# A two-layer trunk on eight cores: cross scores and spatial products of the first layer in another order

### What is the reference?

```python
def gmlp_spatial_gating(z_in, ln_g, ln_b, w_s, b_s):          # layer 0
    z = gelu(z_in)
    u, v = z[..., :768], layer_norm(z[..., 768:], ln_g, ln_b)
    # blocks of 128 positions, 4 groups of 192 channels, w masked by 64-chunks
    sv = einsum('gts,bnsgc->bntgc', w, v) + b_s
    return u * sv

def memory_cross_attention(xq, mem, ln_mem, w_mem_kv, q_norm, k_norm):   # 4 heads of 64
    q = rms_norm(xq, q_norm)
    kv = rms_norm(mem, ln_mem) @ w_mem_kv
    k, v = rms_norm(kv[..., :256], k_norm), kv[..., 256:]
    return softmax(q @ k.T * 64 ** -0.5) @ v

for i in range(2):
    proj = rms_norm(x, ln_mix[i]) @ w_in[i]
    tok = gmlp_spatial_gating(...) if i == 0 else swa_gqa_sinks(...)
    cross = memory_cross_attention(...)
    x = x + concatenate([tok, cross]) @ w_out[i]
    h = rms_norm(x, ln_mlp[i])
    x = x + square(relu(h @ w_up[i])) @ w_down[i]             # 1024 -> 4096 -> 1024
```

### What does the change do?

It reorders work of the first layer and leaves the arithmetic as it is. On TensorE the cross scores come ahead of both spatial products, and the transposes GT_0 behind both. On VectorE the keys are scaled (`mem_keys`) ahead of the rest of the LayerNorm, the maxima ahead of the gates, and the second gate ahead of the low part of GT_0. On ScalarE the exponentials come ahead of the high part of GT_0, with one activation added that loads their table early, and one weight split (OUT0_1.1) comes after them.

```diff
--- before.py
+++ after.py
@@ -131,7 +131,7 @@
     panel("P3", range(1), N // 2, 4, end=False)
     order += ["XQT", "KT0_0", "KT0_1"]
     panel("P3", range(1, 2), N // 2, 4)
-    order += ["SV_0", "XS_0", "XS_1", "GT_0", "SV_1"]
+    order += ["XS_0", "XS_1", "SV_0", "SV_1", "GT_0"]
     for i, after in ((0, ["GT_1", "XPT_0", "XPT_1"]), (1, ["XO"]), (2, []), (3, [])):
         for h in range(2):
             panel(f"OUT0_{h}", [i], end=i == 3)
@@ -712,7 +712,8 @@
             release(act.activation(qT0[0:HD, :], ready("XQT", True)[0:HD, :], ACT.Copy), "XQT")
             splits.through("OUT0_0.0")
             release(act.activation(u0[:, N:], ready("P3", True)[:, 0:TOK - N], ACT.Gelu, scale=r_bc), "P3")
-            splits.through("OUT0_1.1")
+            act.activation(ms, ones[:], ACT.Exp)
+            splits.through("OUT0_1.0")
 
             def cross_exp(name, h0, n):
                 b = ready(name, True)
@@ -729,9 +730,9 @@
                                                                   tiles.stop - tiles.start),
                                ACT.Copy).then_inc(mix_hi_done, 1)
 
-            mix_part("GT_0", slice(0, 3), P, mix_hi)
             for i in range(2):
                 cross_exp(f"XS_{i}", 2 * i, 2)
+            mix_part("GT_0", slice(0, 3), P, mix_hi)
             splits.through("OUT0_1.2")
             mix_part("GT_1", slice(3, 6), P, mix_hi)
             for m in range(MT):
@@ -1013,10 +1014,6 @@
             centred(v0, ln_mv, P)
             head_scale(km, n0_ss[:, XH:], 6, n0_r[:, XH:], MT * XH).then_inc(heads_ready, 1)
             splits.through("P3.1")
-            link(centred(v0a, lna_mv, CHUNK))
-            for t, p, r in ((v0, P, ln_r[:, 0:1]), (v0a, CHUNK, ln_r[a, 1:2])):
-                ins = dve.scalar_tensor_tensor(t[0:p, :], t[0:p, :], r, ln_rows[0:p, R_B:R_B + TOK], ALU.mult, ALU.add)
-            ins.then_inc(v_ready, 1)
 
             def mem_keys(layer):
 
@@ -1028,6 +1025,10 @@
                                               cols[0:HD, C_XQ[layer]:C_XQ[layer] + 1], ALU.mult, ALU.mult), name)
 
             mem_keys(0)
+            link(centred(v0a, lna_mv, CHUNK))
+            for t, p, r in ((v0, P, ln_r[:, 0:1]), (v0a, CHUNK, ln_r[a, 1:2])):
+                ins = dve.scalar_tensor_tensor(t[0:p, :], t[0:p, :], r, ln_rows[0:p, R_B:R_B + TOK], ALU.mult, ALU.add)
+            ins.then_inc(v_ready, 1)
 
             def gate(name, g0):
                 b = ready(name, True)
@@ -1038,13 +1039,16 @@
                                                    u0[:, s], ALU.add, ALU.mult)
                 release(ins, name)
 
-            dve_read("P2", True)
-            gate("SV_0", 0)
-            splits.through("OUT0_0.0")
             for i in range(2):
                 h = slice(2 * i, 2 * i + 2)
                 link(dve.tensor_reduce(mx0[:, h], v3(ready(f"XS_{i}", True), 2), AX, ALU.max))
                 dve.tensor_scalar(mx0[:, h], mx0[:, h], -QK_SCALE, None, ALU.mult).then_inc(max_ready, 1)
+            dve_read("P2", True)
+            gate("SV_0", 0)
+            splits.through("OUT0_0.0")
+            dve_read("P3", True)
+            gate("SV_1", 2)
+            splits.through("OUT0_1.0")
             mixes = [0]
 
             def mix_lo_part(name, tiles, width, hi, lo, at_=0):
@@ -1056,9 +1060,6 @@
                                           hi[:, tiles, 0:width].bitcast(F32), ALU.subtract), name)
 
             mix_lo_part("GT_0", slice(0, 3), P, mix_hi, mix_lo)
-            splits.through("OUT0_1.0")
-            dve_read("P3", True)
-            gate("SV_1", 2)
             splits.through("OUT0_1.1")
             for i in range(2):
                 dve_read(f"XS_{i}", True)
@@ -1387,8 +1388,6 @@
             keys_by_features(0, km, 2)
             end(project3(xg_hi, xg_lo, gate, names("P3", 1), False, True), "P3")
 
-            pe.wait_ge(v_ready, 1)
-            pe.wait_ge(ws_in, 32)
             a = slice(0, CHUNK)
 
             def spatial(i):
@@ -1399,7 +1398,6 @@
                     pe.matmul(o[:, s], ws_main[:, g, :], v0[:, c], start=True, stop=False)
                     ins = pe.matmul(o[:, s], ws_a[a, g, :], v0a[a, c], start=False, stop=True)
                 end(ins, f"SV_{i}")
-            spatial(0)
             wait_read(pe, "XQT")
             for m in range(MT):
                 wait_read(pe, f"KT0_{m}")
@@ -1410,6 +1408,10 @@
                     ins = pe.matmul(o[:, j * MEM:(j + 1) * MEM], qT0[0:HD, h * P:(h + 1) * P], kmemT[0:HD, h, :],
                                     start=True, stop=True)
                 end(ins, f"XS_{i}")
+            pe.wait_ge(v_ready, 1)
+            pe.wait_ge(ws_in, 32)
+            for i in range(2):
+                spatial(i)
 
             def gated_by_features(i):
                 name = f"GT_{i}"
@@ -1421,7 +1423,6 @@
                 end(ins, name)
 
             gated_by_features(0)
-            spatial(1)
 
             o = {}
             source = {k: "GT_0" if k < 3 else "GT_1" if k < QT else "XO" for k in range(KT)}
```

### What did one profiled run look like?

One profiled execution on the slowest core, in us unless ns is written; L12 is line 12 of the kernel. 1 busy time (PEld: TensorE's weight loads), 2 busy tenths in 40 slices (PEclk: granted clock), 3 DMA queues, 4 the chain that ended last, 5 costly groups with the idle time before them and its releaser, 6 DMA issues.

```text
span 309.1 us, 3452 instructions; the slowest of 8 cores (302.4 to 309.1 us)
## 1 busy us (share of the span) xinstructions
PE 285.5 (92%) x1255; PEld 182.8 (59%) x1255; DVE 172.0 (56%) x278; ACT 156.4 (51%) x246; POOL 1.5 (0%) x7
## 2 busy tenths in 40 slices
PE   2789998699999999999999999988989999999973
PEld 2578867568778888888888844875333333333210
DVE  0599999867899999997899413273111000000001
ACT  2599963945788888889987232573110000000000
POOL 0000000000000000001000000000000000000000
PEclk9979999956999999999999999998788888888867
DMA  7999999958989999999999999999999999999961
GB/s 179 341 350 332 345 312 342 339 210 228 312 277 297 292 329 344 345 344 345 347 331 330 338 351 320 349 340 342 346 347 346 336 347 335 342 312 334 287 235 34
DMA packets 16080, 96.66 MB, mean 313 GB/s; under 512 B 1920, under 2 KB 2432, under 8 KB 5824
## 3 DMA queue, kind: packets, MB, share of 16 engines
q1 hardware_dynamic: 16064, 96.45, 93.6%
HBM read 96.18 MB, written 0.26 MB: 312 GB/s over the span
## 4 chain that ended last, share of the span: by engine, by line
PE 71%; DVE 16%; DMA 9%; issue 1%; ACT 1%; SPq 0%; DVEq 0%
PE bank L1272 22%; PE bank L1236 12%; PE bank L1238 11%; PE bank L1237 11%; DMA w_raw_late<-in_W 7%; DVE w_lo L521 6%; PE bank L1535 3%; DMA w_raw<-in_W 2%; PE bank L1509 2%; PE bank L1467 1%; PE bank L1410 1%; DVE hid_lo L885 1%; PE bank L1400 1%; PE bank L1655 1%; PE bank L1399 1%
## 5 line engine op out<-in xcount | busy, mean ns | idle before, releaser
L521 DVE TENSOR_TENSOR w_lo<-w_raw,w_hi 128x1024 fp32r<-128x1024 f32 (+1 forms) x92 | 105.8, 1194 | 4.6 <-ACT w_hi L623 4.3
L623 ACT ACTIVATE w_hi<-w_raw 128x1024 fp32r<-128x1024 f32 (+1 forms) x92 | 92.6, 1039 | 10.4 <-PE bank L1238 8.7
L1236 PE MATMUL bank<-w_hi,xg_hi 128*128 128x512 f32 (+1 forms) x96 | 38.9, 405 | 1.5 <-DVE w_lo L521 1.2
L1236 PE MATMUL bank<-w_hi,hid_hi 128*128 128x512 f32 x96 | 39.2, 408 | 0.0
L1238 PE MATMUL bank<-w_lo,hid_hi 128*128 128x512 f32 x96 | 38.4, 400 | 0.0
L1237 PE MATMUL bank<-w_hi,hid_lo 128*128 128x512 f32 x96 | 38.4, 400 | 0.0
L1237 PE MATMUL bank<-w_hi,xg_lo 128*128 128x512 f32 (+1 forms) x96 | 37.7, 392 | 0.0
L1238 PE MATMUL bank<-w_lo,xg_hi 128*128 128x512 f32 (+1 forms) x96 | 37.6, 391 | 0.0
L1272 PE MATMUL bank<-w_raw,xg 128*64 128x512 f32 x104 | 26.9, 670 | 0.0
L1236 PEld LDWEIGHTS bank<-w_hi,xg_hi 128*128 128x128 f32 x96 | 18.8, 195 | 6.4 <-DVE w_lo L521 2.8
L1201 DVE SCALAR_TENSOR_TENSOR x<-bank,small,x 128x256 f32<-128x256 f32 x2 | 0.9, 480 | 37.5 <-PE bank L1272 37.5
(11 more groups left out here) (214 smaller groups left out, 295.9 us busy)
## 6 DMA issues: line engine op xcount, KB each, us to landing
w_raw<-in_W SPq DMA_DIRECT2D x65, 1024.0 KB, 14.8
w_raw_late<-in_W SPq DMA_DIRECT2D x14, 1024.0 KB, 22.6
w_raw<-in_W SPq DMA_DIRECT2D x8, 512.0 KB, 28.8
w_raw_late<-in_W SPq DMA_DIRECT2D x6, 512.0 KB, 20.8
w_raw<-in_W SPq DMA_DIRECT2D x2, 768.0 KB, 14.3
w_raw<-in_W SPq DMA_DIRECT2D x4, 256.0 KB, 6.9
memT<-in_memT_d SPq DMA_DIRECT2D x1, 1024.0 KB, 15.6
w_raw<-in_rows_d SPq DMA_DIRECT2D x1, 768.0 KB, 26.9
```

What stands on the lines that cost most here:

```text
L521: eng.tensor_tensor(part(w_lo, h % SPLIT, name), part(w_raw, raw_slot(h), name), part(w_hi, h % SPLIT, name).bitcast(F32), ALU.subtract).t ...
L623: act.activation(part(w_hi, h % SPLIT, name), part(w_raw, raw_slot(h), name), ACT.Copy).then_inc(w_hi_done, 1)
L1236: pe.matmul(o, hi, wh, start=start, stop=False)
```

### How long did it take before?

| | |
|---|---|
| median of 3 runs | 312.1 us (311.78 to 312.49) |
| profiled execution, time | 311.24 us |
| its span, core 1 (slowest; cores 302.4 to 309.1) | 309.1 us |
| granted TensorE clock, mean of core 1 | 0.904 |
| PE, DVE, ACT busy | 92%, 56%, 51% of the span |
| DMA | 96.66 MB, mean 313 GB/s |
| chain that ended last | PE 71%, DVE 16%, DMA 9% |

### What was expected?

TensorE's wait for the LayerNorm and the stopped weight-load queue set the pace; about 0.4 us lost on TensorE against a quarter to a third of 1 to 3.5 us won for transfers gave about 0.5 us less: 311.6 us, range 309.7 to 313.3.

### Did it help?

New time over old: 1.0042, so close to no change.

| | kernel before | changed kernel |
|---|---|---|
| median of 23 runs | 311.56 us | 313.0 us |
| ratio of the two | | 1.0042 (1.0025 to 1.0060) |
| profiled span, slowest core | 309.1 us (core 1) | 311.4 us (core 2) |
| PE busy | 92% | 87% |
| DMA, mean | 313 GB/s | 310 GB/s |

The change made the kernel slower by 0.42%, about 1.3 us.

A forecast was written before the change was run, and what follows sets the result against it.

The forecast's parts named there:

- the sum: Whole change: about 0.4 us lost on TensorE against 1 to 3.5 us won for transfers, about 0.5 us less.
- the new wait: TensorE between last spatial product and output projection: VectorE's gate, split, low part 2.5 us, transposes cover 0.9; 1.6 us idle.
- the wait ahead of the spatial products: TensorE's 1.21 us idle for the LayerNorm before the first spatial product goes; the LayerNorm ends near 60.8, under the scores.
- The sum for TensorE: Up to the output projection: 1.2 us of idle time go and 1.6 come, about 0.4 us lost.
- a quarter to a third: Part of the 1 to 3.5 us won for transfers that reaches the end, since later stages keep TensorE busy too.
- Nothing waited for them: Exponentials on ScalarE, with their 1.28 us table load: they come earlier, but nothing had waited for them.
- the shorter stop of the load queue: Weight loads ahead of 69.2 us: spatial products end at 65.6 to 68.2, giving transfers 1 to 3.5 us back.
- its strongest rival: End follows TensorE alone, spatial products at half clock; 1.6 us new idle passes through: 313.3 us; chance of slower 0.27.

### Why was the prediction wrong?

It forecast 311.6 us, slightly faster than the 312.1 us then measured; the kernel became slower, 313.0 us against 311.56, ratio 1.0042 (1.0025 to 1.0060). The step that failed is the sum: 0.4 us lost on TensorE against a part of 1 to 3.5 us won for transfers. TensorE lost about 1.1 us on its way to the output projection, and no gain of the transfers is left behind the next stage.

**The main cause.** The change puts the transposes of the gated values behind both spatial products. VectorE's work on them then stands between the last spatial product and the output projection: gate 0.74 us, weight split 1.22, low part 0.55. TensorE, which before went straight on or waited at most 1.1 us, starts the projection 2.6 us behind the last spatial product, 1.76 to 2.1 of them idle. Moving these transposes alone, in the kernel before, made it 1.2% slower (ratio 1.0118, 1.0052 to 1.0184; the exponentials, late in that kernel, held the projection back by another 0.94 us), and two more splits in the same place of the changed kernel 1.8% (1.0047 to 1.0306). In the changed kernel TensorE reaches the feed-forward stage 0.7 us later where its clock was halved in this stretch (28.0 us from the input projection's end against 27.3), and 0.6 to 1.2 us later where it had been halved ahead of it (22.8 to 23.2 against 22.0 to 22.2). On the latter only 0.2 to 0.3 us of that is idle time: the scores, now first, fell into the halved clock there and took 2.2 to 2.6 us instead of 1.89. Of 312 us this is 0.2 to 0.4%, in the lower part of the measured 0.25 to 0.60%. What the rest is, if there is one, stays open. With the transposes put back between the products the ratio was 1.0019 (0.9990 to 1.0048), and 1.0034 (0.9977 to 1.0090) on another occasion, which agrees but doesn't separate it from the changed kernel.

**Right: the new wait was seen, and its size.** The prediction added up gate, split and low part to 2.5 us from the end of the last spatial product, less 0.9 for the transposes, 1.6 us of idle time. Measured: 2.6 us, and 1.76 to 2.1 of idle time. The Trainium skill, page "TensorE: Matmul & The Clock Gate", section "Architectural detail: the array is 16× 32×32, not 1× 128×128", says of ScalarE and VectorE that they are strict first in, first out; by that rule the low part can't pass the split. The trace agrees: the high part was ready at 70.46, the split ran from 69.87 to 71.09, and the low part, 0.55 us, began only at 71.00, at the split's end.

**Wrong: the wait ahead of the spatial products was said to go.** The LayerNorm was said to end under the scores, which were taken at 2.8 to 3.4 us. In the kernel before they took 3.61 us on the core that was read, where the granted clock was 0.50 for most of them; in the changed kernel, at full clock, they took 1.98 us. The keys, 1.52 us on VectorE ahead of the LayerNorm, are therefore not covered, and 0.72 us of the 1.2 us wait stay. The sum for TensorE was 0.4 us lost; with this it is 1.1 us of idle time (1.2 goes, 0.7 and 1.6 come), against 1.28 measured on cores with a halved clock (1.20 before, 2.48 after). The output projection started 1.07 us later there, counted from the end of the input projection (11.02 before, 12.09 after), and 0.7 of that are left at the feed-forward stage. This term alone nearly turns the sign: a quarter to a third of 1 to 3.5 us is 0.25 to 1.2 us, so with 1.1 us lost the sum runs from 0.85 us slower to 0.1 faster. As it stood it ran from 0.15 slower to 0.8 faster, and the 0.5 us said of it lay above its middle.

**Missed: waits of other cores, which the change does remove.** The prediction read one core. On five cores of the kernel before, the output projection waited 1.1 us for the exponentials, which held its PSUM bank, and on four of them the transposes of the probabilities waited 0.8 us more for VectorE. "Nothing waited for them" held for the core that was read and two others. The early exponentials are the good part of the change: with late ones, the move of the transposes alone cost 1.2%, the whole change 0.4%. That other kernel also kept the 1.2 us wait for the LayerNorm and the late scores, so the difference is not theirs alone.

**Wrong: the shorter stop of the load queue was said to be worth a quarter to a third of itself.** The stop did get shorter: on the core with a halved clock the last spatial product ended 1.6 us earlier, counted from the end of the input projection, and idle transfers in 64 to 80 us fell from 2.6 to 1.7 us on average. But in 80 to 104 us they rose from 2.0 to 3.5 us (1.2 and 4.4 us in a second trace), so in sum 0.5 to 1.0 us more were lost and nothing was won. The traces fit this reading: in the feed-forward stage the loads wait for weight splits, which wait for TensorE; there TensorE sets the pace (23.42 us busy out of 24, before and after), and DMA is busy 0.89 of the time before and 0.80 to 0.85 after on the late cores. Transfers gained ahead of it were only made to wait there, and from 104 to 280 us the DMA engines were busy 0.99 to 1.00 of the time in either kernel, so nothing made up for the idle ones.

A longer stop alone, in the kernel before, bears on it from the other side. With the load held 3.2 to 4.1 us longer, the transfers were idle for 2.0 us more ahead of 80 us and 2.0 less behind it (3.3 more and 1.9 less in a second trace), and the ratio was 1.0051 (1.0001 to 1.0101) and 1.0027 (0.9989 to 1.0064), where the full 3.2 us would have been 1.010. So at most a part of a stop's change reaches the end here. These ratios leave room for anything from none to some 60% of it; they don't refute a quarter to a third as such. That the gain came to nothing in this change is read from the traces and was not tested by itself.

The prediction did name the winning side as its strongest rival: the end follows TensorE alone, 313.3 us. It had the direction and nearly the number. Its mechanism holds in part: the new idle time came about, but only 0.7 us of it were left at the feed-forward stage, and in the second layer TensorE waited 11.3 to 15.0 us for loads, so it doesn't set the end alone. What of its lateness reaches the end has to do so by way of the loads, and this last step stays open: with the transposes put back between the products the transfers were idle for less than in the kernel before (3.0 to 3.2 us against 4.6), and the kernel was no faster. That the number came so near is partly luck.

### What carries over to other kernels?

When work is packed closer on the busiest engine, list what the helper engines owe between its last instruction and the next stage, in their order; work that was hidden under the piece that moved is now exposed. Before a gap in the load queue is counted as lost, look at the DMA share of the next stage: where it is already below 1.00, as it was here (0.89), there is idle time in which part or all of the gap can be made up. Never take a duration from a row in which the granted clock changed, and read more than one core.

### What did the runs show of the hardware?

The cores of one execution took this stretch at very different clocks, with one program. In the kernel before the granted clock was back at 1.00 ahead of the output projection on four cores, which took 22.0 to 22.2 us from the input projection to the feed-forward stage, and at 0.50 through most of it on three, which took 27.3 us. These 5.2 us are seven times what the change adds to the stretch. Not all of them are a loss, since the four had their halved clock earlier (between 57 and 63 us) and left the input projection at 61.3 to 62.2 us, the three at 58.0 to 60.8; at the feed-forward stage the four arrived at 83.3 to 84.4 us and the three at 85.3 to 88.1. The Trainium skill, page "TensorE: Matmul & The Clock Gate", section "What's actually happening", has two states of the array's clock, 1.2 and 2.4 GHz, with the lower one granted when the engine has been idle. The traces agree as far as both levels are seen and that a wait of 2.1 us (the transposes of the keys' features waiting for VectorE) began ahead of every fall. But on four cores the clock fell within about 1 us of the end of that wait, on three some 6 us behind it, and on one 12 us behind it.
